# Sums of weight blocks issued as small paced transfers, and mixer steps moved into the middle of products

## The chip, the cores and the metric

One core of a Trainium2 chip runs the whole kernel. The metric is device time in microseconds (us) of one launch. Five engines matter: PE (TensorE, the matrix products), DVE (VectorE), ACT (ScalarE), POOL (GpSimd) and SP (SyncE, which here only issues DMA transfers). The core has 16 DMA engines. The transfers that SP issues and those that POOL issues stand in two queues over the same 16.

## The reference

Two layers over 1040 tokens (16 learned ones and 1024) of width 1024. Each layer has four mixers that share one input projection and one output projection, and a gated MLP with a short causal convolution. Cut to what matters here:

```python
for i in range(DEPTH):
    proj = h @ w_in[i]
    ...
    mix = jnp.concatenate([y_conv, y_swa, y_ret, y_rwkv], axis=-1) @ w_out[i]
    h = layer_norm(ALPHA * h + mix, ln1_g[i], ln1_b[i])
    h = layer_norm(ALPHA * h + conv_glu_ffn(h, ffn_w_up[i], ffn_conv_w[i], ffn_w_down[i]), ln2_g[i], ln2_b[i])

def conv_glu_ffn(h, w_up, conv_w, w_down):
    z = causal_dwconv(h @ w_up, conv_w)
    u, gate = jnp.split(z, 2, axis=-1)
    return (jax.nn.silu(gate) * u) @ w_down
```

## The kernel before

**Stages.** Tokens are cut into four chunks of 256 (the first also holds the 16 learned ones), so there are eight chunk-layers u = 0 to 7: u = 0 to 3 are layer 0, u = 4 to 7 layer 1. A chunk-layer has four stages, called here in(u) (25 blocks of the input projection, 17 in one case), out(u) (8 blocks of the output projection), up(u) and dn(u) (the two halves of the MLP). `all_blocks` writes down their order: out(u), in(u+1), up(u), dn(u), and so on; the position of a block in that list is `AT`, and PE adds one to the semaphore `blk` as each block ends. The last blocks of in(u) are called sq0, sq1, sk and sv.

**Weights.** Every block needs 512 KB of weights, which SP loads into one of five buffers (`slots`), in the order of use (`USES`); a load starts when the block five places earlier has ended, so four loads are ahead of PE. In the same program SP has small transfers that turn rows for the position coding (`turn_retention`, `turn_attention`, `turn_key`), and it takes everything strictly in order.

**Seven products.** From u = 1 on, up(u) is computed in 11 groups (`GROUPS`) of 7 products in place of 8 (Strassen's scheme in Winograd's form, `up_by_seven`). A product is one block of 8 matmuls in the code, each of which appears as two instructions in the trace. Four of the seven use sums of weight blocks. They are built in a DRAM tensor `wsum`, 4 sums for each of 11 groups and each layer, by transfers of POOL alone: 4 plain copies, and 4 transfers that add while they write. The chain for a group is S1 = A21 + A22, S3 = A11 + A21, S2 = A11 + S1, S4 = A12 + S2. SP waits for all sums of a layer before it loads the first of them, `us0_1`, in up(1) for layer 0 and in up(4) for layer 1.

**When the sums are made.** Before, POOL moves 4 or 3 groups with one transfer (`SUM_PARTS`), 2048 or 1536 KB, and issues them back to back, with waits only for the steps of the chain. `copy_blocks(0)` and `add_first(0)` run after the first chunk's `rwkv(0)`, `add_second(0)` and `add_third(0)` after `rwkv(1)`; for layer 1 the first two run after `rwkv(2)`, which lies at the start of up(1), the last two after `rwkv(3)`, at the start of up(2). POOL's arithmetic is only the three small operations per group of `rwkv`.

**Lanes.** While up(u) and dn(u) run, the mixers of chunk u+1 are worked on in two lanes, `rwkv(u+1)` and `side(u+1)`. All engines' programs are Python generators: the main program yields, and `together` then takes one step of each lane. Each of PE, ACT and DVE has its own main program and its own lanes, with the same number of yields; step k of a lane on one engine answers step k or k-1 on another. In a group of seven products, numbered s = 0 to 6, all three engines yield behind s = 1, 3, 5 and 6:

```python
ins.then_inc(S["blk"], 1)
if s in (1, 3, 5, 6):
    yield
```

Results of products go alternately to two banks of PSUM; ACT copies each out (L981, L983), and the product after next needs that copy done (`bank_free`). DVE adds parts of the products and runs the convolution of the group before (`conv`, four calls at s = 0, 0, 1, 2).

Of the kernel before, what the change touches and what calls it, by code (L numbers as in the profile page):

```python
# [7 lines left out]
ALU = mybir.AluOpType  # L8
# [3 lines left out]
DEPTH, D, META, SEQ = 2, 1024, 16, 1024  # L12
TOK = META + SEQ
P = 128
KD = D // P
# [12 lines left out]
NCH = len(CHUNKS)  # L28
# [31 lines left out]
SUM_PARTS = [(0, 4), (4, 8), (8, GROUPS)]  # L60


def up_names(u):
# [114 lines left out]
BLOCKS = all_blocks()  # L178
AT = {key: i for i, key in enumerate(BLOCKS)}
assert len(AT) == len(BLOCKS)  # L180


def by_vector(name):
# [130 lines left out]
def build(nc, x, meta, weights, params, ln_in, ln_rows, consts, tables, out):  # L314
    with ExitStack() as ctx:
# [184 lines left out]
        def _(sp):  # L500
# [27 lines left out]
            for i, (l, which, u, name, q) in enumerate(USES):  # L528
# [11 lines left out]
                        turn_key(u0)  # L540
                if name[:2] == "us":
                    if name == "us0_1" and u == (1, NCH)[l]:
                        done = 16 * len(SUM_PARTS) * (l + 1)
                        sp.wait_ge(S["ws_first"], 2 * done)
                        sp.wait_ge(S["ws_second"], done)
                        sp.wait_ge(S["ws_third"], done)
                    source = weights[l, which] if STEPS7[int(name[-1])][0] == "A" else wsum[l, which[0], which[1]]
                else:
                    source = weights[l, which]
# [21 lines left out]
        def _(g):  # L571
# [32 lines left out]
            def block_of(l, kind, part):  # L604

                g0, g1 = part
                if kind[0] == "A":
                    a = N_IN + KD + {"A11": 0, "A12": 1, "A21": 2, "A22": 3}[kind]
                    return weights[l, a + 4 * g0:a + 4 * (g1 - 1) + 1:4].rearrange("g p w -> p g w")
                return wsum[l, g0:g1, SUMS.index(kind)].rearrange("g p w -> p g w")  # L610

            def copy_blocks(l):

                for part in SUM_PARTS:
                    for kind, first in (("S1", "A21"), ("S3", "A11"), ("S2", "A11"), ("S4", "A12")):
                        g.dma_start(block_of(l, kind, part), block_of(l, first, part)).then_inc(S["ws_copy"], 16)

            def add_first(l):
                g.wait_ge(S["ws_copy"], 16 * 4 * len(SUM_PARTS) * (l + 1))
                for part in SUM_PARTS:  # L620
                    for kind, more in (("S1", "A22"), ("S3", "A21")):
                        g.dma_start(block_of(l, kind, part), block_of(l, more, part), accum_op=ALU.add).then_inc(S["ws_first"], 16)

            def add_second(l):
                g.wait_ge(S["ws_first"], 16 * 2 * len(SUM_PARTS) * (l + 1))
                for part in SUM_PARTS:
                    g.dma_start(block_of(l, "S2", part), block_of(l, "S1", part), accum_op=ALU.add).then_inc(S["ws_second"], 16)

            def add_third(l):
                g.wait_ge(S["ws_second"], 16 * len(SUM_PARTS) * (l + 1))  # L630
                for part in SUM_PARTS:
                    g.dma_start(block_of(l, "S4", part), block_of(l, "S2", part), accum_op=ALU.add).then_inc(S["ws_third"], 16)

            rwkv(0)
            copy_blocks(0)
            add_first(0)
            for u in range(NU):
                if u + 1 < NU:
                    rwkv(u + 1)
                if u == 0:  # L640
                    add_second(0)
                    add_third(0)
                if u == 1:
                    copy_blocks(1)
                    add_first(1)
                if u == 2:
                    add_second(1)
                    add_third(1)
                if u - 1 >= NU - NCH:
                    store(u - 1)  # L650
            store(NU - 1)
# [5 lines left out]
        def _(a):  # L657
# [297 lines left out]
            def ffn(u):  # L955
# [8 lines left out]
                if seven(u):  # L964
                    for g in range(GROUPS):
# [9 lines left out]
                        for s in range(7):  # L975
# [7 lines left out]
                                act(dst[s], src, ACT.Copy).then_inc(S["evA"], 1)  # L983
                            if g and s in (2, 4):
                                silu(2 * g - 2 + (s == 4))
                            if s in (1, 3, 5, 6):
                                yield
                    silu(KF - 2)
                    silu(KF - 1)
# [57 lines left out]
        def _(pe):  # L1047
# [529 lines left out]
            def up_by_seven(u, h):  # L1577
# [5 lines left out]
                for g in range(GROUPS):  # L1583
                    base = AT[u, f"us{g}_0"]
                    for s in range(7):
                        w = next_slot()
                        bank_free(base + s)
                        if g == 0 and s == 1:
                            pe.wait_ge(S["tsum"], 4 * (FAST.index(u) + 1))
                        dst = product_at(u, base, s)  # L1590
                        for e in range(2):
                            for k in range(4):
                                ins = mm(dst[:, e * n:(e + 1) * n], w[:, (4 * e + k) * P:(4 * e + k + 1) * P], moving[s][k],  # L1593
                                         start=s in (0, 1, 5) and e == 0 and k == 0, stop=k == 3, skip_group_check=True)
# [75 lines left out]
        def _(v):  # L1670
# [529 lines left out]
            def up(u):  # L2200
# [16 lines left out]
                if seven(u):  # L2217
                    h = n // 2
                    old, new = slice(2, 2 + h), slice(2 + h, 2 + n)
                    for g in range(GROUPS):  # L2220
                        base, nth, r0 = AT[u, f"us{g}_0"], FAST.index(u) * GROUPS + g, 4 * (g % 2)
                        one, two = raw[:, r0:r0 + 2, :], raw[:, r0 + 2:r0 + 4, :]
                        for s in range(7):
# [19 lines left out]
                            if s in (1, 3, 5, 6):  # L2243
# [217 lines left out]
```

## Time and profile before

| | us |
|---|---|
| median of 3 runs | 3158.23 (3150.69 to 3163.85) |
| the profiled execution, its own time | 3156.53 |
| its span, first to last instruction | 3154.8 |
| PE busy | 3075.7 (97%) |
| DVE busy | 1458.5 (46%) |
| ACT busy | 920.4 (29%) |
| POOL busy | 83.1 (3%) |

The span is the time from the first to the last instruction of the core; the time of the execution is 1.7 us longer. PE is busy nearly always, so that what can be won lies in what PE waits for, and in what PE has to do. A busy PE is not a PE at its peak: matmuls overlap, and the share counts overlapping ones once.

### The profile page before, as it was taken

The page shows a single profiled execution, that of the slowest core. Times are in us where ns is not written, and L with a number is a line of the kernel's source. Part 1 is how long each engine was busy: PE and PEld are TensorE (multiplying, and loading weights), DVE is VectorE, ACT ScalarE, POOL GpSimd, SP SyncE. Part 2 cuts the span into 40 slices and gives each one's busy share as a digit, 9 for nine tenths or more (in the row PEclk, how much of TensorE's full clock was granted, in tenths as well). Part 3 has the DMA queues.
Part 4 walks back from the last instruction along what each step waited for, and adds up shares of the span by engine and source line. Part 5 has one row for each costly group of instructions (what it writes and reads, how often), then busy time and mean ns, then how long its engine had stood idle before and what let it go on. Part 6 is the DMA issues. An engine that isn't in the chain of part 4 may idle for free.

```text
span 3154.8 us, 59938 instructions
## 1 busy us (share of the span) xinstructions
PE 3075.7 (97%) x25404; PEld 2755.6 (87%) x25404; DVE 1458.5 (46%) x3528; ACT 920.4 (29%) x2334; POOL 83.1 (3%) x95
## 2 busy tenths in 40 slices
PE   9998999999889999999999999999999999999998
PEld 7777788889878888988999889988899889998997
DVE  4345552355532555335563355625456163652551
ACT  3323440234411333113341234303243042421320
POOL 0001000001000010000000000000000000000000
PEclk9999999999999999999999999999999999999999
DMA  6699944459994489644666455754558445675883
GB/s 220 208 325 244 218 144 149 152 162 347 358 292 155 153 255 283 224 155 137 217 201 202 152 163 184 257 184 147 174 181 293 154 150 176 211 257 162 276 285 114
DMA packets 194169, 656.09 MB, mean 208 GB/s; under 512 B 19296, under 2 KB 38880, under 8 KB 193648
## 3 DMA queue, kind: packets, MB, share of 16 engines
q1 hardware_dynamic: 169456, 555.78, 53.2%
q0 software_dynamic: 24448, 96.47, 12.0%
q8 instruction: 203, 3.33, 0.4%
q14 instruction: 62, 0.51, 0.0%
HBM read 640.53 MB, written 96.47 MB: 234 GB/s over the span
## 4 chain that ended last, share of the span: by engine, by line
PE 91%; DMA 4%; DVE 3%; ACT 1%; issue 0%; SPq 0%; POOL 0%; DVEq 0%; ACTq 0%
PE psum L1069 33%; PE psum L1593 27%; PE psum L1611 19%; DMA slots<-wsum 2%; PE psum L1063 2%; PE psum L1085 1%; PE psum L1345 1%; DMA slots<-in_weights 1%; PE psum L1370 1%; PE psum L1357 1%; PE psum L1418 1%; PE psum L1296 1%; PE psum L1527 0%; DMA gT<-gT 0%; PE psum L1510 0%
## 5 line engine op out<-in xcount | busy, mean ns | idle before, releaser
L1069 PE MATMUL psum<-hT,slots 128*128 128x256 f32 (+1 forms) x3904 | 887.9, 386 | 2.6 <-ACT hT L677 2.1
L1069 PEld LDWEIGHTS psum<-hT,slots 128*128 128x128 f32 x3904 | 737.8, 190 | 127.6 <-issue 6.4
L1593 PE MATMUL psum<-tsum,slots 128*128 128x128 f32 (+1 forms) x4928 | 609.0, 278 | 25.5 <-ACT raw L983 8.7
L1611 PE MATMUL psum<-gT,slots 128*128 128x256 f32 (+1 forms) x2816 | 617.3, 381 | 2.1 <-DMA slots<-in_weights 2.1
L1593 PEld LDWEIGHTS psum<-tsum,slots 128*128 128x128 f32 x4928 | 577.1, 193 | 42.0 <-issue 21.6
L1611 PEld LDWEIGHTS psum<-gT,slots 128*128 128x128 f32 x2816 | 534.7, 190 | 80.3 <-DMA slots<-in_weights 2.6
L1593 PE MATMUL psum<-hT,slots 128*128 128x128 f32 (+1 forms) x3696 | 454.2, 276 | 10.3 <-DMA slots<-in_weights 8.2
L1593 PEld LDWEIGHTS psum<-hT,slots 128*128 128x128 f32 x3696 | 432.0, 192 | 13.9 <-DMA slots<-in_weights 9.1
L1716 DVE SCALAR_TENSOR_TENSOR hT<-hT,psum 128x256 f32<-128x256 f32 (+2 forms) x128 | 54.0, 423 | 583.7 <-PE psum L1611 476.9
L1069 PE MATMUL psum<-mixT,slots 128*128 128x256 f32 (+2 forms) x1024 | 226.5, 381 | 2.4 <-DMA slots<-in_weights 1.2
L1069 PEld LDWEIGHTS psum<-mixT,slots 128*128 128x128 f32 x1024 | 194.3, 190 | 31.4 <-issue 3.1
L688 ACT ACTIVATE scr<-hT 128x256 f32<-128x256 f32 (+2 forms) x120 | 47.8, 421 | 558.8 <-DVE hT L1734 538.2
L983 ACT ACTIVATE part<-psum 128x256 f32<-128x256 f32 (+1 forms) x231 | 88.3, 382 | 257.1 <-PE psum L1593 257.0
L983 ACT ACTIVATE raw<-psum 128x256 f32<-128x256 f32 (+1 forms) x154 | 58.7, 381 | 208.6 <-PE psum L1593 207.9
L981 ACT ACTIVATE raw<-psum 128x256 f32<-128x256 f32 (+1 forms) x154 | 58.9, 383 | 195.5 <-PE psum L1593 195.5
L2211 DVE TENSOR_SCALAR gT<-raw,par 128x256 f32<-128x256 f32 (+2 forms) x176 | 62.4, 354 | 83.4 <-ACT raw L981 42.9
L2229 DVE TENSOR_TENSOR raw<-raw,part 128x256 f32<-128x256 f32 (+1 forms) x77 | 32.7, 425 | 132.7 <-ACT part L983 132.5
L2215 DVE SCALAR_TENSOR_TENSOR gT<-raw,par,gT 128x256 f32<-128x256 f32 (+2 forms) x176 | 86.5, 492 | 6.3
L2213 DVE SCALAR_TENSOR_TENSOR gT<-raw,par,gT 128x256 f32<-128x256 f32 (+2 forms) x176 | 86.5, 491 | 6.2
L2215 DVE SCALAR_TENSOR_TENSOR tmpG<-raw,par,tmpG 128x256 f32<-128x256 f32 (+2 forms) x176 | 85.8, 487 | 6.3
L2213 DVE SCALAR_TENSOR_TENSOR tmpG<-raw,par,tmpG 128x256 f32<-128x256 f32 (+2 forms) x176 | 85.7, 487 | 6.2
L962 ACT ACTIVATE tmpG<-tmpG 128x256 f32<-128x256 f32 (+2 forms) x176 | 72.8, 413 | 43.0 <-DVE tmpG L2215 42.6
(280 smaller groups left out, 2660.1 us busy)
## 6 DMA issues: line engine op xcount, KB each, us to landing
slots<-in_weights SPq DMA_DIRECT2D x715, 512.0 KB, 3.6
slots<-wsum SPq DMA_DIRECT2D x308, 512.0 KB, 4.4
wsum<-in_weights POOLq DMA_DIRECT2D x24, 2048.0 KB, 18.6
wsum<-in_weights POOLq DMA_DIRECT2D x12, 1536.0 KB, 19.9
wsum<-wsum POOLq DMA_DIRECT2D x8, 2048.0 KB, 18.0
wsum<-wsum POOLq DMA_DIRECT2D x4, 1536.0 KB, 28.7
hT<-in_x SPq DMA_DIRECT2D x8, 512.0 KB, 5.5
out<-prpt POOLq DMA_DIRECT2D x8, 512.0 KB, 5.4
```

The source lines that it names most:

```text
L688: act(sqb[:, m % 3, :n], hT[:, m, t0:t0 + n], ACT.Square).then_inc(S["ln_sq"], 1)
L962: act(tmpG[:, m % 2, :n], tmpG[:, m % 2, :n], ACT.Silu).then_inc(S["g_silu"], 1)
L981: act(dst[s], src, ACT.Identity, scale=-1.0).then_inc(S["evA"], 1)
L983: act(dst[s], src, ACT.Copy).then_inc(S["evA"], 1)
L1063: return pe.transpose(dst, src, ident[:n, :n])
L1069: ins = mm(psum[:, i % 2, :n], lhsT, rhs, start=k == 0, stop=k == len(pairs) - 1)
L1593: ins = mm(dst[:, e * n:(e + 1) * n], w[:, (4 * e + k) * P:(4 * e + k + 1) * P], moving[s][k], start=s in (0, 1, 5) and e == 0 and k == 0, ...
L1611: ins = mm(psum[:, i % 2, :n], w[:, e * P:(e + 1) * P], gT[:, k, first:first + n], start=k == 0, stop=k == KF - 1)
L1716: stt(x, x, ALPHA, psum[:, i % 2, :n], ALU.mult, ALU.add).then_inc(S["evV"], 1)
L2211: k = step(ts(y, src[:, 2:2 + n], par[:, w + 2:w + 3], None, ALU.mult))
L2213: k = step(stt(y, src[:, 1:1 + n], par[:, w + 1:w + 2], y, ALU.mult, ALU.add))
L2215: stt(y, src[:, 0:n], par[:, w:w + 1], y, ALU.mult, ALU.add).then_inc(S["fconv"], 1)
```

## The change

**Sums.** `sum_points` lists positions in the order of blocks and spreads 88 transfers of each layer over them: for layer 0 over in(0), eight blocks of in(1) that come early, out(0), in(1), the blocks of up(0) from the 13th on, dn(0), out(1) and in(2); for layer 1 over dn(u), out(u+1), in(u+2) for u = 1, 2, 3. `weight_sums` goes through 14 waves (`WAVES`); a wave copies group w, makes the first additions of group w-1, S2 of group w-2 and S4 of group w-3, each by one transfer of 512 KB. Before each transfer POOL waits on `blk` until its position has ended, and before some on the transfers of earlier waves. The last point of layer 0 is the block sk of in(2), that of layer 1 the block sk of in(5); the transfer there is S4 of the last group, which also waits for S2 of that group, issued one point earlier (the block sq1). SP's wait ahead of `us0_1` stays, with the new count.

**Lane steps.** PE now yields inside products: after 14, 28 and 42 of the group's 56 matmuls, and after the last. ACT and DVE yield behind s = 0, 2, 4 and 6.

```diff
+def sum_points(l):
+    spare = []
+    for u in (range(2) if l == 0 else range(1, NCH)):
+        for i, (v, name) in enumerate(BLOCKS):
...
+    spare = sorted(set(spare))
+    ops = 8 * GROUPS
+    return [spare[len(spare) * i // ops] for i in range(ops)]
...
-                        done = 16 * len(SUM_PARTS) * (l + 1)
+                        done = 16 * GROUPS * (l + 1)
                         sp.wait_ge(S["ws_first"], 2 * done)
...
-            def add_third(l):
-                g.wait_ge(S["ws_second"], 16 * len(SUM_PARTS) * (l + 1))
-                for part in SUM_PARTS:
-                    g.dma_start(block_of(l, "S4", part), block_of(l, "S2", part), accum_op=ALU.add).then_inc(S["ws_third"], 16)
...
+                for w in range(WAVES):
+                    if 1 <= w <= GROUPS:
+                        yield in_time()
+                        g.wait_ge(S["ws_copy"], 64 * (before + w))
+                        g.dma_start(block_of(l, "S1", w - 1), block_of(l, "A22", w - 1), accum_op=ALU.add, max_dma_last_dim=4096).then_inc(S["ws_first"], 16)
+                        yield in_time()
+                        g.dma_start(block_of(l, "S3", w - 1), block_of(l, "A21", w - 1), accum_op=ALU.add, max_dma_last_dim=4096).then_inc(S["ws_first"], 16)
+                    if 3 <= w:
+                        yield in_time()
+                        g.wait_ge(S["ws_second"], 16 * (before + w - 2))
+                        g.dma_start(block_of(l, "S4", w - 3), block_of(l, "S2", w - 3), accum_op=ALU.add, max_dma_last_dim=4096).then_inc(S["ws_third"], 16)
+                    if w < GROUPS:
+                        for kind, first in (("S1", "A21"), ("S3", "A11"), ("S2", "A11"), ("S4", "A12")):
+                            yield in_time()
+                            g.dma_start(block_of(l, kind, w), block_of(l, first, w), max_dma_last_dim=4096).then_inc(S["ws_copy"], 16)
+                    if 2 <= w <= GROUPS + 1:
+                        yield in_time()
+                        g.wait_ge(S["ws_first"], 32 * (before + min(w, GROUPS)))
+                        g.dma_start(block_of(l, "S2", w - 2), block_of(l, "S1", w - 2), accum_op=ALU.add, max_dma_last_dim=4096).then_inc(S["ws_second"], 16)
+            def sums_until(l, limit):
+                while pending[l] is not None and pending[l] < limit:
+                    g.wait_ge(S["blk"], pending[l] + 1)
+                    pending[l] = next(sums[l], None)
+            sums_until(0, AT[0, "rq0"])
             rwkv(0)
-            copy_blocks(0)
-            add_first(0)
             for u in range(NU):
+                first_up = AT[u, up_names(u)[0]]
+                if u < 2:
+                    sums_until(0, first_up)
+                if 1 < u <= NCH:
+                    sums_until(1, first_up)
                 if u + 1 < NU:
                     rwkv(u + 1)
...
-                            if s in (1, 3, 5, 6):
+                            if s % 2 == 0:
                                 yield
...
+                                if (s, e, k) in ((1, 1, 1), (3, 0, 3), (5, 0, 1)):
+                                    yield
                         ins.then_inc(S["blk"], 1)
-                        if s in (1, 3, 5, 6):
+                        if s == 6:
                             yield
```

The change `s % 2 == 0` stands in ACT's `ffn` and in DVE's `up`; the inner yield and `s == 6` stand in PE's `up_by_seven`.

POOL around the end of `rwkv(0)`, before: the three `tensor_tensor` rows of `rwkv`, then the 18 large transfers of layer 0, then those of `rwkv(1)` (wsum is the DRAM tensor of sums, in_weights the weights).

```order
L592 TENSOR_TENSOR wset<-wset,con 128x512
L616 DMA wsum<-in_weights 128x4x1024 x8
L616 DMA wsum<-in_weights 128x3x1024 x4
L622 DMA wsum<-in_weights 128x4x1024 x4
L622 DMA wsum<-in_weights 128x3x1024 x2
L587 TENSOR_TENSOR wset<-wset,con 128x8x64
```

Now the last transfers of layer 0, ahead of `rwkv(2)` (whose first row is the last here):

```order
L645 DMA wsum<-in_weights 128x1024
L647 DMA wsum<-in_weights 128x1024
L651 DMA wsum<-wsum 128x1024
L659 DMA wsum<-wsum 128x1024
L651 DMA wsum<-wsum 128x1024
L659 DMA wsum<-wsum 128x1024
L651 DMA wsum<-wsum 128x1024
L610 TENSOR_TENSOR wset<-wset,con 128x8x64
```

The large transfers are gone from between the two `rwkv`, and S2 (L659) and S4 (L651) of the last group stand next to each other at the end of in(2).

PE in the first group of up(1), before (L1593 is a product, the other rows are lane steps; x8 is one whole product here):

```order
L1593 MATMUL psum<-hT,slots 128x128 x8
L1593 MATMUL psum<-tsum,slots 128x128 x8
L1277 MATMUL psum<-con,rows 128x64 x32
L1063 MATMUL psum<-con,rows 128x128 x4
L1593 MATMUL psum<-tsum,slots 128x128 x8
L1593 MATMUL psum<-hT,slots 128x128 x8
L1296 MATMUL psum<-rows 64x128 x8
```

and now (L1624 is the product):

```order
L1624 MATMUL psum<-hT,slots 128x128 x8
L1624 MATMUL psum<-tsum,slots 128x128 x6
L1308 MATMUL psum<-con,rows 128x64 x32
L1094 MATMUL psum<-con,rows 128x128 x4
L1624 MATMUL psum<-tsum,slots 128x128 x10
L1624 MATMUL psum<-hT,slots 128x128 x4
L1327 MATMUL psum<-rows 64x128 x8
```

The first lane step has moved from behind the second product into it, two matmuls before its end, and the second into the fourth product.

ACT at the same place, before (L981 and L983 copy products out; L813 to L905 are the first lane step):

```order
L983 ACTIVATE raw<-psum 128x2x128
L981 ACTIVATE raw<-psum 128x2x128
L813 ACTIVATE wset<-psum 128x2x4x64 x2
L818 ACTIVATE wset<-psum 128x2x2x64
L820 ACTIVATE wset<-psum 128x2x2x64
```

and now (L1012 and L1014 copy out; L844 is the first row of the lane step, L936 its last):

```order
L1014 ACTIVATE raw<-psum 128x2x128
L844 ACTIVATE wset<-psum 128x2x4x64 x2
L849 ACTIVATE wset<-psum 128x2x2x64
L851 ACTIVATE wset<-psum 128x2x2x64
L849 ACTIVATE scr<-psum 128x2x2x64
L851 ACTIVATE wset<-psum 128x2x2x64
L936 ACTIVATE prpt<-psum 128x256
L1012 ACTIVATE raw<-psum 128x2x128
```

The lane step has moved ahead of the copy of the second product.

## Rows read from the trace of the kernel before

**Rows 1.** The page, busy time, share of the span and instructions of each engine.
```profile
PE 3075.7 (97%) x25404; PEld 2755.6 (87%) x25404; DVE 1458.5 (46%) x3528; ACT 920.4 (29%) x2334; POOL 83.1 (3%) x95
```

**Rows 2.** The page, the chain of work that ended last, by engine.
```profile
PE 91%; DMA 4%; DVE 3%; ACT 1%; issue 0%; SPq 0%; POOL 0%; DVEq 0%; ACTq 0%
```

**Rows 3.** The chain in order of time: start us, us, what.
```profile
1298.52 75.98 PE psum L1611 x352
...
2012.33 51.81 PE psum L1593 x464
```

**Rows 4.** Waits of PE: us in total, times, longest us.
```profile
PE psum L1593 <- DMA slots<-in_weights: 15.6, 10, 2.1
PE psum L1593 <- DMA slots<-wsum: 10.2, 7, 2.7
...
PE psum L1245 <- DVE Zb L2014: 7.0, 5, 1.4
```

**Rows 5.** Stretches: us, busy us of each engine (instructions), PEclk, DMA share, GB/s.
```profile
220.00:303.00 83.00, 79.76 (x452) 68.07 (x450) 38.52 (x91) 27.59 (x68) 5.91 (x5) 1.00 0.99 243
840.00:928.00 88.00, 68.72 (x485) 64.27 (x485) 35.07 (x88) 13.93 (x40) 6.06 (x5) 0.92 1.04 292
1900.00:2060.00 160.00, 157.51 (x2026) 150.70 (x2025) 98.72 (x237) 63.44 (x163) 1.82 (x2) 1.00 0.70 227
2070.00:2140.00 70.00, 70.00 (x326) 61.18 (x326) 6.76 (x16) 0.42 (x1) 0.00 (x0) 1.00 0.48 153
```

**Rows 6.** Timeline of PE, first rows of up(1), dn(1), up(2), dn(2), up(4), dn(4), up(5), dn(5).
```profile
702.90 1.95 PE L1593 MATMUL psum<-hT,slots 128*128 128x128 f32 x16
...
913.90 3.50 PE L1611 MATMUL psum<-gT,slots 128*128 128x256 f32 x10 [2.08 <-DMA slots<-in_weights]
...
1111.61 1.95 PE L1593 MATMUL psum<-hT,slots 128*128 128x128 f32 x16
...
1298.35 3.83 PE L1611 MATMUL psum<-gT,slots 128*128 128x256 f32 x17
...
1886.00 1.95 PE L1593 MATMUL psum<-hT,slots 128*128 128x129 f32 x16
...
2063.99 3.19 PE L1611 MATMUL psum<-gT,slots 128*128 128x256 f32 x14
...
2261.42 1.95 PE L1593 MATMUL psum<-hT,slots 128*128 128x128 f32 x16
...
2440.98 3.19 PE L1611 MATMUL psum<-gT,slots 128*128 128x256 f32 x14
```

**Rows 7.** The page, GpSimd's queue: packets, MB, share of 16 engines.
```profile
q0 software_dynamic: 24448, 96.47, 12.0%
```

**Rows 8.** Transfers from 2060, 219, 360 us, whole span: count, KB, us to landing.
```profile
slots<-in_weights SPq DMA_DIRECT2D x55, 512.0 KB, 3.4
...
slots<-in_weights SPq DMA_DIRECT2D x21, 512.0 KB, 9.2
...
gT<-gT SPq DMA_DIRECT2D x4, 32.0 KB, 14.1
...
wsum<-wsum POOLq DMA_DIRECT2D x2, 2048.0 KB, 15.8
...
out<-prpt POOLq DMA_DIRECT2D x8, 512.0 KB, 5.4
```

**Rows 9.** Timeline of PE around 300 us: start us, us, and idle before.
```profile
308.40 1.22 PE L1465 MATMUL psum<-rows 64*128 64x128 f32 x8 [8.13 <-ACT prpt L905]
```

**Rows 10.** Timeline of up(4): two PE rows, two ACT rows of a lane.
```profile
1971.54 2.02 PE L1593 MATMUL psum<-tsum,slots 128*128 128x129 f32 x16 [0.86 <-ACT raw L983]
...
1976.76 0.27 PE L1245 MATMUL psum<-Zb,wset 64*64 64x64 f32 x2 [1.42 <-DVE Zb L2014]
...
1942.30 1.28 ACT L928 ACT_TABLE_LOAD   x1
...
1945.41 0.19 ACT L930 ACTIVATE small<-small 128x4 f32<-128x4 f32 x1
```

More of the change, by code:

```diff
@@ L59 @@
 SUMS = ["S1", "S3", "S2", "S4"]
-SUM_PARTS = [(0, 4), (4, 8), (8, GROUPS)]
+WAVES = GROUPS + 3
 def up_names(u):
@@ L180 @@
 assert len(AT) == len(BLOCKS)
+def sum_points(l):
+    spare = []
+    for u in (range(2) if l == 0 else range(1, NCH)):
+        for i, (v, name) in enumerate(BLOCKS):
+            kind = name[:2]
+            if l == 0 and u == 0 and v == 0 and (name in IN_TILES or kind == "ou"):
+                spare.append(i)
+            if l == 0 and u == 0 and v == 1 and name in IN_TILES:
+                spare.append(i)
+            if l == 0 and u == 0 and v == 0 and kind == "up" and int(name[2:]) >= 12:
+                spare.append(i)
+            if (l or u == 0) and v == u and kind == "dn":
+                spare.append(i)
+            if (l or u == 0) and v == u + 1 and kind == "ou":
+                spare.append(i)
+            if (l or u == 0) and v == u + 2 and name in IN_TILES:
+                spare.append(i)
+    spare = sorted(set(spare))
+    ops = 8 * GROUPS
+    return [spare[len(spare) * i // ops] for i in range(ops)]
 def by_vector(name):
@@ L602, in store, with block_of @@
                         g.dma_start(out[0, P * (j - 1):P * j, :], obuf[:, i % 2, :]).then_inc(s_out[i % 2], 16)
-            def block_of(l, kind, part):
-                g0, g1 = part
+            def block_of(l, kind, group):
                 if kind[0] == "A":
-                    a = N_IN + KD + {"A11": 0, "A12": 1, "A21": 2, "A22": 3}[kind]
-                    return weights[l, a + 4 * g0:a + 4 * (g1 - 1) + 1:4].rearrange("g p w -> p g w")
-                return wsum[l, g0:g1, SUMS.index(kind)].rearrange("g p w -> p g w")
@@ L612, in copy_blocks @@
-            def copy_blocks(l):
-                for part in SUM_PARTS:
[L615 to L627, printed above, removed]
-            def add_third(l):
-                g.wait_ge(S["ws_second"], 16 * len(SUM_PARTS) * (l + 1))
-                for part in SUM_PARTS:
-                    g.dma_start(block_of(l, "S4", part), block_of(l, "S2", part), accum_op=ALU.add).then_inc(S["ws_third"], 16)
+                    return weights[l, N_IN + KD + 4 * group + {"A11": 0, "A12": 1, "A21": 2, "A22": 3}[kind]]
@@ new lines, in block_of, with weight_sums, in_time @@
+                return wsum[l, group, SUMS.index(kind)]
+            def weight_sums(l):
+                points, at, before = sum_points(l), 0, GROUPS * l
+                def in_time():
+                    nonlocal at
+                    at += 1
+                    return points[at - 1]
+                for w in range(WAVES):
[17 more added lines that the diff above has]
+                        g.dma_start(block_of(l, "S2", w - 2), block_of(l, "S1", w - 2), accum_op=ALU.add, max_dma_last_dim=4096).then_inc(S["ws_second"], 16)
@@ L634, in _ @@
+            sums = [weight_sums(l) for l in range(DEPTH)]
+            pending = [next(sums[l], None) for l in range(DEPTH)]
+            def sums_until(l, limit):
[3 more added lines that the diff above has]
+            sums_until(0, AT[0, "rq0"])
             rwkv(0)
-            copy_blocks(0)
-            add_first(0)
             for u in range(NU):
+                first_up = AT[u, up_names(u)[0]]
[3 more added lines that the diff above has]
+                    sums_until(1, first_up)
@@ L638, in _ @@
                 if u + 1 < NU:
                     rwkv(u + 1)
[L640 to L648, printed above, removed]
                 if u - 1 >= NU - NCH:
@@ L2242, in up @@
                                 v.wait_ge(S["cadd"], 3 * nth + 3)
-                            if s in (1, 3, 5, 6):
+                            if s % 2 == 0:
                                 yield
```

## The prediction

> **What bounds the kernel now.** I read the page's busy times first: PE is busy for 3075.7 us, 97% of the span [rows 1], so all that PE waits for is below 80 us. The chain of work that ended last says the same from the other side: 91% of it is PE, 4% DMA, 3% DVE [rows 2]. What PE does besides waiting stays, so a change that moves no arithmetic can win some tens of us at most. Third, the waits of PE by name: 25.8 us for weights in `slots`, 15.6 from the plain weights and 10.2 from the sums, all before products of the seven-product groups (L1593) [rows 4]. Fourth, the stretches: where POOL makes sums (220 to 303 us, and 840 to 928 us in up(1)) the DMA engines are busy 0.99 and 1.04 of the time, against 0.70 in the up stage without sums from 1900 us and 0.48 in the down stage from 2070 us [rows 5]. The reader is to see that the sums fill the DMA engines wherever they run, and that they run in the one kind of stage whose own loads already take 0.70. In 840 to 928 us the granted clock falls to 0.92, between its full level of 2.4 GHz and the lower one, while PE pauses between products [rows 5].
>
> Fifth, the stages as wholes, since a wait list misses what follows from a wait (the slower matmuls after it). From the first product of up to the first matmul of dn: up(1) takes 913.90 - 702.90 = 211.0 us, up(2) 186.7, up(4) 178.0, up(5) 179.6 [rows 6]. All four have the same 77 products and the lanes of a chunk with two tiles; up(1) carries in addition two tiles of transposes and up(5) does too, up(2) and up(4) carry none. So up(5) is the measure for up(1), and up(4) for up(2).
>
> **Sums leave up(1) and up(2).** No point of `sum_points` lies there, so I take the whole excess: 211.0 - 179.6 = 31.4 us and 186.7 - 178.0 = 8.7 us [rows 6], together **-40.2**. The listed waits alone would give 25.8 [rows 4], which is the lower bound; the difference is late copies by ACT and matmuls at the lower clock.
>
> **The late turn of the key.** At 308.40 us PE waits 8.13 us for ACT [rows 9]. The cause is a DMA: the turn of sk (`turn_key`, four transfers of 32 KB) takes 14.1 us to land beside the 2048 KB additions [rows 8], and DVE, which works in order, stands behind it. In the change one or two transfers of 512 KB are in flight at that place, both copies. A wait of 8.13 us goes if the turn lands that much sooner, in 6 us. I take **-8.1**; it could be 0 if the small packets still queue as long.
>
> **What the sums cost in their new places.** Queue q0 took 12.0% of 16 engines over the span [rows 7], 379 us in all, 189 us per layer. Layer 1's points lie over three times the way from dn to up, for instance 2063.99 to 2261.42, 197.4 us [rows 6]: 189 / 592 = 0.32 on top of 0.48 [rows 5], 0.80. That is near the 0.70 of a plain up stage, and a block there lasts 16 x 75.98 / 352 = 3.45 us against 16 x 51.81 / 464 = 1.79 us for a product [rows 3], so four loads ahead are 13.8 us there and 7.1 in up. Even a load that takes 9.2 us, as beside the large additions [rows 8], lands in time. Cost 0; the cover is these 13.8 us.
>
> **A new wait: the gate at up(1) and up(4).** SP still waits for all sums of a layer ahead of `us0_1`, and now the last one is issued when sk has ended; call that T. S2 of the last group goes out at T - 3.45 (sq1 ends), S4 waits for it, and only then comes the load. No row shows one addition of 512 KB by itself. Nearest is POOL's other transfer of that size, the output tiles, 5.4 us [rows 8]; below it a quarter of 15.8 us for 2048 KB, 4.0, above it 9.2, a load beside large additions [rows 8]. With 5.4: S2 lands at T + 1.95, S4 at T + 7.35, the load after 3.4 us [rows 8] at T + 10.75. PE needs it after sv and `us0_0`, at T + 3.45 + 1.79 = T + 5.24: a stall of 5.5 us. Behind the waiting SP stand `turn_attention`, `turn_key` and the next loads, eight small transfers and three large ones that otherwise were long issued, and DVE waits for the turns; I add 1.5 and take 7 at each gate, **+14**. Bounds: 3.4 + 8.0 - 3.45 - 5.24 = 2.7 each with 4.0, and 18.9 with 9.2 for all three.
>
> The Trainium skill (DMA: Bandwidth & Descriptors, Anatomy of one DMA) gives a transfer issued from GpSimd a fixed 2.0 us and its bytes over 436 GB/s, an estimate of 3.2 us for 512 KB. By that the stall is 1.1 us in place of 5.5 at each gate and the sum 9 us lower; the 5.4 us of the output tiles speaks for the longer one.
>
> **The lane steps.** Nothing is added on any engine; positions change. On PE the gaps between lane steps were 2, 2, 1 and 2 products, and are now 1.75 each (14 matmuls of 56 in a group). In up(4) the waits at products are 0.86 us (ACT's copy behind a lane's exponentials) and 1.42 us (Zb of DVE, behind its convolution) [rows 10], and the latter is 7.0 us in five stages [rows 4]. DVE now reaches its first step after two convolutions in place of three, but PE too arrives earlier, by a quarter product. Against it stands ACT: its step now comes ahead of the copy of a product that is about to end. PE needs that copy 1.79 us after that end [rows 3], 2.24 us after the first lane step; before it had two products, 3.6 us. A long ACT step such as that of 1942.30 to 1945.6 us, 3.3 us [rows 10], then stalls PE by up to 3.3 + 0.4 - 1.8 = 1.9 us. I take **0**: both are small and opposed. Bounds: -14 (0.86 + 1.42 in six stages) and +25 (1.9 us at each of 13 tiles with such a step).
>
> **Sum**, against the profiled execution's own 3156.53 us (span 3154.8 and 1.7 around it, 1.7 us below the median of the three runs): -40.2 - 8.1 + 14 + 0 = -34.3, which gives **3122.2 us**. The bound for a visible change, 0.5%, is about 16 us.
>
> **Rivals.**
> *Contention moves along.* The transfers in new places slow loads and turns as before; the key's turn stays late and at the gates everything takes 9.2 us. For it: shares reach 0.99 wherever sums run [rows 5]. Against: the rate is a third. Time: 3156.5 - 40.2 + 2 x 18.9 = 3154.
> The Trainium skill (DMA: Bandwidth & Descriptors, Measured) asks for DMAs of 1 MiB and more, which speaks against this change; by its fixed cost four transfers of 512 KB take 12.8 us where one of 2048 KB takes 6.8, an estimate that would push the sums' share in the new places near 1 and so lead to this rival.
> *ACT's steps ahead of the copies cost PE.* All 13 long steps stall by 1.9 us: 3122 + 25 = 3147. For it: the 0.86 us wait of this kind exists already with more slack [rows 10]. Against: only the first two steps of a group have less than 2.5 us.
> *The waves fall behind (slower).* POOL waits inside a wave for earlier transfers; if they run one after another, the last sums are still to be done when SP reaches the gate. Layer 0 has 88 transfers in 702.90 us [rows 6], 8.0 us each. From there every tenth of a us costs 8.8 us at up(1); at 8.6 us, below the 9.2 of a load in full contention [rows 8], it is 53 us: 3175. For it: 9.2 us for 512 KB has been seen. Against: 5.4 us in the same queue, and most points wait for transfers issued three or more points earlier, so they overlap.
> That the change doesn't do what it says is excluded by the order of POOL and PE, where the rows stand moved.
>
> **Numbers.** Forecast 0.67, its own range 3104 to 3142 (the gates' lower bound and the lanes' gain below, 10 us at each gate and some lane cost above); contention moves 0.13; ACT's steps 0.12; waves behind 0.08. Faster by over 0.5% is the forecast and a little of the ACT case, 0.70; the two rivals at 3147 and 3154 are within 0.5%, 0.21; slower is the waves, 0.09. The range, 3102 to 3154, takes in the forecast and both middle rivals.
>
> **What would show it.** Up(1) near 186 us from its first product to dn(1), up(2) near 178, with no wait for `slots` except at the gates. A wait of PE for `slots<-wsum` of some 5 us at the second product of up(1) and of up(4), up(4) growing to 185. No wait of 8 us near 300 us. Up(5) within 2 us of 179.6. The forecast is wrong if the share of DMA in the dn and in stages from 914 us on is near 1, if waits for `slots` appear in them, if up(5) grows by over 3 us, or if the gate's wait is above 15 us.

## The result and the profile after

The changed kernel takes 3131.54 us (median of 5 runs, 3131.06 to 3132.8); the kernel before, on the same chip, 3158.14 (5 runs, 3150.69 to 3163.85). The ratio is 0.9918, 95% interval 0.9902 to 0.9933. The forecast was 3122.2, with a range of 3102 to 3154: faster was right, but 26.6 us came of some 34.

The page of the changed kernel first: busy times, the share of GpSimd's queue q0, and the chain of work that ended last by engine.

```profile
PE 3070.0 (98%) x25404; PEld 2753.3 (88%) x25404; DVE 1461.6 (47%) x3528; ACT 919.7 (29%) x2334; POOL 154.8 (5%) x223
...
q0 software_dynamic: 26496, 96.48, 12.6%
...
PE 94%; DVE 3%; ACT 2%; DMA 1%; issue 1%; SPq 0%; POOL 0%; DVEq 0%; ACTq 0%; POOLq 0%
```

Against [rows 1, 2, 7] POOL is busy 72 us longer with 128 more transfers to issue, and its share of the chain stays 0%; the sums move the same 96.5 MB; DMA's part of the chain falls from 4% to 1%. The two stretches of [rows 5] in which sums ran (columns as there):

```profile
220.00:303.00 83.00, 83.00 (x479) 71.01 (x477) 46.16 (x112) 28.51 (x73) 10.31 (x15) 1.00 0.75 221
840.00:928.00 88.00, 88.00 (x603) 82.78 (x602) 34.40 (x86) 13.49 (x39) 1.62 (x3) 1.00 0.74 247
```

The DMA share is 0.75 and 0.74 in place of 0.99 and 1.04, and PE is busy throughout at the full clock. What is left are PE's waits (us in total, times, longest):

```profile
PE psum L1624 <- DMA slots<-wsum: 14.1, 2, 7.3
PE psum L1624 <- ACT raw L1012: 8.6, 8, 3.4
...
PE psum L1624 <- ACT part L1014: 4.6, 3, 2.4
PE psum L1624 <- ACT raw L1014: 3.3, 5, 0.7
```

Against [rows 4] the waits for plain weights are gone (15.6 us), those for sums are 2 in place of 7 and yet 14.1 us in place of 10.2, and the waits for ACT's copies of products (`raw` and `part`) are 16.5 us in place of 9.9. By stage the timeline of PE tells more than the waits. First rows of up(1), dn(1), up(2), dn(2), up(4), dn(4):

```profile
690.03 1.95 PE L1624 MATMUL psum<-hT,slots 128*128 128x128 f32 x16
...
884.39 5.78 PE L1644 MATMUL psum<-gT,slots 128*128 128x256 f32 x26
...
1080.10 1.95 PE L1624 MATMUL psum<-hT,slots 128*128 128x128 f32 x16
...
1258.35 3.83 PE L1644 MATMUL psum<-gT,slots 128*128 128x256 f32 x17
...
1851.90 1.95 PE L1624 MATMUL psum<-hT,slots 128*128 128x129 f32 x16
...
2039.06 8.15 PE L1644 MATMUL psum<-gT,slots 128*128 128x256 f32 x37
```

Differences of such first rows, in us, for every stage that changed by more than 0.3 (and up(5), which the forecast used):

| stage | before | after | difference | forecast |
|---|---|---|---|---|
| in(0) | 177.9 | 176.6 | -1.3 | 0 |
| in(1) and up(0) | 277.3 | 265.6 | -11.7 | -8.1 |
| up(1) | 211.0 | 194.4 | -16.6 | -31.4 + 7 |
| dn(1) | 78.0 | 76.0 | -2.0 | 0 |
| up(2) | 186.7 | 178.2 | -8.5 | -8.7 |
| up(3) | 186.9 | 192.8 | +5.9 | 0 |
| up(4) | 178.0 | 187.2 | +9.2 | +7 |
| up(5) | 179.6 | 179.8 | +0.2 | 0 |
| up(7) | 141.6 | 142.1 | +0.5 | 0 |

They sum to -24.3, with 0.2 more in up(6) to -24.1; the spans differ by 3154.8 - 3130.9 = 23.9. Three things are to be explained: the gates cost more than forecast, up(1) came out 5 us longer even without its gate, and up(3) grew.

**The gate.** The chain of waits through up(1)'s start (start, us, what):

```profile
675.95 7.35 PE psum L1100 x34
683.30 0.28 issue
683.59 5.59 DMA wsum<-wsum
689.18 0.02 issue
689.21 0.02 POOLq L650
689.22 0.54 issue
689.76 5.37 DMA wsum<-wsum
...
695.21 3.56 DMA slots<-wsum
```

S2 of the last group takes 5.59 us, S4 behind it 5.37, the load 3.56: the forecast's chain. PE's rows at both gates:

```profile
698.82 2.93 PE L1624 MATMUL psum<-tsum,slots 128*128 128x128 f32 x12 [6.83 <-DMA slots<-wsum]
...
1861.17 2.95 PE L1624 MATMUL psum<-tsum,slots 128*128 128x129 f32 x12 [7.32 <-DMA slots<-wsum]
```

The stall is 6.83 and 7.32 us, not 5.5. And it goes on after the stall. Stretches around the first gate (columns of [rows 5]):

```profile
694.00:698.80 4.80, 0.00 (x0) 0.00 (x0) 0.00 (x0) 0.00 (x0) 0.00 (x0) 0.79 0.56 168
698.80:702.00 3.20, 3.19 (x18) 2.96 (x20) 2.25 (x6) 0.00 (x0) 0.00 (x0) 0.50 0.70 217
702.00:706.00 4.00, 4.00 (x54) 3.88 (x51) 2.15 (x8) 2.32 (x8) 0.00 (x0) 0.79 0.84 298
706.00:710.00 4.00, 3.91 (x92) 3.44 (x91) 0.73 (x2) 0.81 (x3) 0.00 (x0) 1.00 0.93 350
```

While PE stood still the granted clock fell to its lower level, 1.2 GHz (0.50); PE then ran 3.2 us at 0.50 and 4.0 at 0.79, a loss of 1.6 + 0.8 = 2.4 us, which makes 9.2 us with the stall. At the second gate the lower level ended sooner behind the stall:

```profile
1861.00:1865.00 4.00, 3.83 (x40) 3.61 (x42) 2.28 (x6) 0.00 (x0) 0.00 (x0) 0.60 0.65 193
```

4 us at 0.60, the first 0.17 of them still in the stall, lose 1.5 us. With the stall of 7.32 that makes 8.8 of the 9.2 us by which up(4) grew.

**Up(3).** ACT's lane step (start us, us, operation):

```profile
1524.76 1.08 ACT L844 ACTIVATE wset<-psum 128x512 f32<-128x512 f32 x2 [1.35 <-PE psum L1308]
...
1526.97 1.28 ACT L959 ACT_TABLE_LOAD   x1
...
1529.44 0.19 ACT L961 ACTIVATE small<-small 16x4 f32<-16x4 f32 x1
1529.54 0.62 ACT L1014 ACTIVATE part<-psum 128x256 f32<-128x256 f32 x2
```

and PE's three waits in that stage:

```profile
1469.38 1.13 PE L1624 MATMUL psum<-hT,slots 128*128 128x128 f32 x8 [1.12 <-ACT raw L1012]
...
1530.04 1.19 PE L1624 MATMUL psum<-hT,slots 128*128 128x128 f32 x4 [2.45 <-ACT part L1014]
...
1633.71 2.02 PE L1624 MATMUL psum<-hT,slots 128*128 128x128 f32 x16 [1.15 <-ACT raw L1012]
```

For 4.87 us, from 1524.76 to 1529.63, ACT works on a lane step: copies of heads, a table load and exponentials. Only then does it copy the products out; PE stood still for 2.45 us. That is the rival on ACT's steps, seen once at full size, not 13 times. Before the two shorter waits, too, a lane row of ACT stands ahead of the copies; there ACT itself had waited for DVE, 1.86 and 3.04 us.

### The profile page after: what moved, and what is told of

The parts are those of the page before. It is cut to its first block, busy times and chain, and to the rows that moved or that the text cites. A ratio compares the mean times of both kernels' runs of the same rounds, so it can differ in the third digit from the quotient of the medians.

```text
span 3130.9 us, 60132 instructions
## 1 busy us (share of the span) xinstructions
PE 3070.0 (98%) x25404; PEld 2753.3 (88%) x25404; DVE 1461.6 (47%) x3528; ACT 919.7 (29%) x2334; POOL 154.8 (5%) x223
## 4 chain that ended last, share of the span: by engine, by line
PE 94%; DVE 3%; ACT 2%; DMA 1%; issue 1%; SPq 0%; POOL 0%; DVEq 0%; ACTq 0%; POOLq 0%
PE psum L1100 34%; PE psum L1624 29%; PE psum L1644 20%; PE psum L1094 2%; PE psum L1116 1%; PE psum L1376 1%; PE psum L1388 1%; PE psum L1401 1%; PE psum L1327 1%; PE psum L1449 1%; PE psum L1558 1%; DMA wsum<-wsum 1%; PE psum L1541 0%; ACT prpt L959 0%; ACT hT L708 0%
## 5 line engine op out<-in xcount | busy, mean ns | idle before, releaser
L1624 PE MATMUL psum<-tsum,slots 128*128 128x128 f32 (+1 forms) x4928 | 602.4, 276 | 17.5 <-DMA slots<-wsum 14.1
L1624 PEld LDWEIGHTS psum<-tsum,slots 128*128 128x128 f32 x4928 | 576.4, 193 | 20.3 <-DMA slots<-wsum 14.5
L1624 PE MATMUL psum<-hT,slots 128*128 128x128 f32 (+1 forms) x3696 | 473.6, 278 | 13.7 <-ACT raw L1012 8.6
L1624 PEld LDWEIGHTS psum<-hT,slots 128*128 128x128 f32 x3696 | 438.5, 192 | 29.7 <-issue 26.0
L1100 PEld LDWEIGHTS psum<-mixT,slots 128*128 128x128 f32 x1024 | 194.4, 190 | 29.8 <-issue 1.5
L1014 ACT ACTIVATE part<-psum 128x256 f32<-128x256 f32 (+1 forms) x231 | 88.5, 384 | 250.5 <-PE psum L1624 250.3
L1014 ACT ACTIVATE raw<-psum 128x256 f32<-128x256 f32 (+1 forms) x154 | 59.0, 383 | 186.7 <-PE psum L1624 185.8
L1012 ACT ACTIVATE raw<-psum 128x256 f32<-128x256 f32 (+1 forms) x154 | 59.1, 384 | 170.4 <-PE psum L1624 169.8
L655 POOL DMA_DIRECT2D wsum<-in_weights x88 | 47.9, 562 | 904.5 <-PE psum L1644 500.6
```

What stands on the lines that cost most here:

```text
L655: g.dma_start(block_of(l, kind, w), block_of(l, first, w), max_dma_last_dim=4096).then_inc(S["ws_copy"], 16)
L1012: act(dst[s], src, ACT.Identity, scale=-1.0).then_inc(S["evA"], 1)
L1100: ins = mm(psum[:, i % 2, :n], lhsT, rhs, start=k == 0, stop=k == len(pairs) - 1)
```

## The experiments

Reading alone leaves open whether gate and lanes are what they seem, whether small transfers or new places won the time, and which engine's lane places matter. Every kernel ran beside the kernel before on the same chip, and nothing of the computation is left out in any.

**1. The sums end eight points earlier.** The change, with the last points taken from the list, so that S4 has landed when SP comes to the gate:

```diff
-    spare = sorted(set(spare))
+    spare = sorted(set(spare))[:-8]
```

> The changed kernel with the last eight positions taken off the list of points in each layer, so that the last sum is issued some eight blocks (27 us) before the up stage. Theory (the gate costs what up(4) shows, 9 us at each of two gates): no wait for the sums at the second product of up(1) and up(4), up(4) back to 178, up(1) at 185, in all 18 us less than the changed kernel, 3113 us. Rival (the gate only shows a wait that another would take over, the turns of attention or the loads behind them): up(4) stays above 183 and the time above 3122.

3112.35 us, ratio to before 0.9867 (0.9852 to 0.9881). Up(1) falls from 194.36 to 185.18 us, up(4) from 187.16 to 178.17; no wait for `slots<-wsum` is left. The second product of up(1) starts 1.78 us after the first:

```profile
689.80 1.95 PE L1624 MATMUL psum<-hT,slots 128*128 128x128 f32 x16
691.58 1.50 PE L1624 MATMUL psum<-tsum,slots 128*128 128x128 f32 x12
```

So the gates cost 9.2 and 9.0 us, and the waves' ends are the reason. Eight points fewer cost next to nothing elsewhere: only in(5) is longer, by 0.3 us. Up(3) takes 191.6 us, 1.2 less than in the change: of its three waits the first, 1.12 us, does not occur here.

**2. The old lane steps.** The change, with the yields of all three engines back behind s = 1, 3, 5, 6:

```diff
-                                if (s, e, k) in ((1, 1, 1), (3, 0, 3), (5, 0, 1)):
-                                    yield
...
-                        if s == 6:
+                        if s in (1, 3, 5, 6):
                             yield
```

(and `s % 2 == 0` back to `s in (1, 3, 5, 6)` in ACT and DVE).

> The changed kernel with the paced sums as they are and the lane steps back where they were on PE, ACT and DVE. Theory (the moved steps cost, since a long ACT step now stands ahead of the copy of a product that has ended): up(3) from 192.8 back to 186.9, up(5) and up(6) 0.2 shorter each, in all 6 to 8 us less than the changed kernel, 3124 us. Rival (the moved steps win elsewhere what up(3) loses, and my stage table hides it): 3131 or more.

3127.57 us, 0.9915 (0.9900 to 0.9930). Up(3) goes back to 186.91 us to the hundredth, so the lane steps cost those 5.9; the other stages differ by -0.5 to +1.8, the most in up(1), where the stall at the gate is 8.36 us in place of 6.83.

**3. The new lane steps alone**, in the kernel before.

```diff
-                            if s in (1, 3, 5, 6):
+                            if s % 2 == 0:
                                 yield
```

(ACT and DVE; PE's inner yields likewise.)

> The kernel before with the moved lane steps alone, the large transfers as they were. Theory: 7 us more than before, up(3) 192.8, up(5) 179.8; up(1) and up(2) unchanged within 2 us, as they are held by loads. Rival (the moved steps are what shortened up(1)): up(1) below 200.

3163.2 us, 1.0026 (1.0016 to 1.0037): a small loss, seen also here as 191.65 us in up(3). That profile's wait for the key near 300 us is 5.86 us, with the same large transfers as before's 8.13 beside it.

**4. Small transfers at the old places.** The kernel before, 11 parts of one group, still back to back (and `max_dma_last_dim` as in the change):

```diff
-SUM_PARTS = [(0, 4), (4, 8), (8, GROUPS)]
+SUM_PARTS = [(g, g + 1) for g in range(GROUPS)]
```

> The kernel before with its transfers cut to 512 KB each but issued back to back at the old places. Theory (the place decides, not the size): the same within 10 us as before, up(1) above 205, DMA share near 1 in it, and the late turn of the key near 300 us still there. Rival (the size decides, smaller transfers let loads through): up(1) below 190 and no 8 us wait near 300 us, 3130 or less.

3150.37 us, 0.9989 (0.9979 to 1.0000): next to nothing. Up(1) takes 210.2 us, as before; up(2) takes 181.9 in place of 186.7.

**5. Large transfers at new places.** The kernel before, layer 1's sums held back until dn(1) and dn(2), still 2048 KB and back to back:

```diff
+                if u == 2:
+                    g.wait_ge(S["blk"], AT[1, "dn0"])
+                    copy_blocks(1)
+                    add_first(1)
+                if u == 3:
+                    g.wait_ge(S["blk"], AT[2, "dn0"])
+                    add_second(1)
+                    add_third(1)
```

(and the calls behind `rwkv(2)` and `rwkv(3)` out).

> The kernel before with layer 1's large transfers moved as they are: copies and first additions from the start of dn(1), the second and third additions from the start of dn(2), with no pacing and no smaller size. Theory (the place decides): up(1) 185 or below, up(2) below 182 and dn(1) at 76, in all about 35 us less than before, with at most some us lost to late turns ahead of up(2) and up(3). Rival (large transfers stop the loads wherever they run, and only pacing helps): waits for weights in dn(1) to in(4), and the sum of the stages from 703 us on shorter by less than 15 us.

3122.1 us, 0.9901 (0.9882 to 0.9921). Up(1) is 186.10 us in place of 211.0 and dn(1) 75.98, with the DMA engines filled in dn(1) by the sums. One stretch of each, the old place in experiment 4, then dn(1) in experiment 5:

```profile
840.00:928.00 88.00, 67.89 (x451) 60.91 (x452) 28.57 (x71) 11.41 (x33) 12.68 (x15) 0.96 1.05 298
```

```profile
889.00:965.00 76.00, 76.00 (x354) 66.96 (x353) 9.45 (x23) 1.50 (x4) 5.12 (x7) 1.00 0.93 353
```

At 1.05 in up(1) PE loses 20 us of 88, as it lost 19 at 1.04 with large transfers [rows 5]; at 0.93 in dn(1) it loses none, with 2048 KB transfers. These transfers run on through in(3), and there too PE loses nothing, although the share is 0.98:

```profile
1010.00:1050.00 40.00, 40.00 (x187) 35.23 (x186) 26.92 (x61) 17.29 (x35) 2.52 (x2) 1.00 0.98 250
```

In(3) takes 91.24 us as before. So in up(1) the place decides, and a full share alone does not: a block of in(3) lasts 91.24 / 25 = 3.65 us, about twice a product of up(1). The loads issued in that stretch land in 9.3 us in the median, which is less than four such blocks (14.6 us) and more than the 7.1 us that the prediction has for four products. The last of these transfers is issued at 1087.35 us, inside up(2); there one load of sums took 13.28 us on the chain, PE waited 4.18 us, and up(2) stayed at 184.6 where the waves bring 178. Whether the size has a part in that is not shown. Layer 0's sums, and with them the additions beside the key's turn near 300 us, were not moved here.

**6. Early sums and old lane steps**, the edits of 1 and 2 together.

> The changed kernel with the sums ending eight blocks earlier and the lane steps back at their old places. Theory (the two costs are independent): 18.5 + 5 us less than the changed kernel, 3107 us, up(3) 186.9, up(1) 185, up(4) 178. Rival (without the gate's pause the old lane steps lose something that the pause hid): 3112 or more.

3106.9 us, 0.9848 (0.9830 to 0.9866). Up(3) 186.91, up(4) 177.97, up(1) 185.93. Gate and lanes are separate costs.

**7. The input-tile step in two.** In up(1) PE still waits 3.36 us for ACT in experiment 1. The rows are already in the change (ACT, then PE, then the clock behind the wait):

```profile
821.78 2.88 ACT L708 ACTIVATE hT<-psum,ln_in_cols 128x128 f32<-128x128 f32 x8
824.52 0.42 ACT L1012 ACTIVATE raw<-psum 128x256 f32<-128x256 f32 x1
```

```profile
825.08 2.43 PE L1624 MATMUL psum<-hT,slots 128*128 128x128 f32 x16 [3.36 <-ACT raw L1012]
```

```profile
825.00:829.00 4.00, 3.92 (x24) 3.95 (x25) 1.20 (x3) 2.30 (x4) 0.00 (x0) 0.69 0.14 40
829.00:835.00 6.00, 6.00 (x52) 6.00 (x51) 1.38 (x5) 3.12 (x11) 0.00 (x0) 0.92 0.65 216
```

The edit is to experiment 6, with the matching extra yields in PE and DVE:

```diff
+                    if j >= 5 and k == 3:
+                        yield
                 ins.then_inc(S["in_hT"], 1)
```

> As the run with early sums and old lane steps, and in up(1) the step in which ACT writes an input tile (eight operations, 2.9 us) is cut in two steps of four. Theory (up(1) stands 5.4 us above up(5) because this step stands ahead of a product's copy and PE stops, after which its clock is low for some us): up(1) 181, in all 4 us less than that run, 3103 us. Rival (the 5.4 us are other work of the input tiles): up(1) stays at 185.

3110.12 us, 0.9859 (0.9838 to 0.9881), no gain. Up(1) does fall by 3.3 to 182.64, so the step did stand there; but up(0) grows by 6.0, where PE now waits for DVE's part of another tile:

```profile
425.34 1.97 PE L1096 MATMUL psum<-con,hT 128*128 128x128 f32 x8 [4.52 <-DVE hT L1734]
```

**8. Only ACT's steps back.** Experiment 1, with ACT's yields behind s = 1, 3, 5, 6 and PE's and DVE's as in the change:

```diff
-                            if s % 2 == 0:
+                            if s in (1, 3, 5, 6):
                                 yield
```

> The changed kernel with the sums ending eight blocks earlier, and only ACT's lane steps back at their old places, PE's and DVE's as in the change. Theory (the loss in up(3) comes from ACT's step standing ahead of the copy): up(3) back to 187.5 or less, the time 3107 us. Rival (it comes from PE's or DVE's new places): up(3) stays at 191.6.

3099.14 us, 0.9825 (0.9807 to 0.9842), 8 us better than experiment 6. So ACT's new places are what cost, and those of PE and DVE together win: up(2), up(4) and up(5) are 1.0 to 1.1 us shorter than in 6, up(1) 4.7.

**9. The input-tile step in two, again**, on experiment 8 and for the last tiles alone (`j >= 7`), with the extra yield in ACT and PE and, unlike experiment 7, none in DVE.

> Early sums, old positions of ScalarE's lane steps, and ScalarE's input-tile step split in two for the last products alone. Theory (the 2.9 us input-tile step ahead of a product's copy is what up(1) still loses; the first split harmed only because it reached the products in up(0) that VectorE feeds late): up(1) 181.2 -> about 179.5, in(1) and up(0) unchanged at 265.6, total about 3097.5. Rival (in up(1) the cost is the loads that the step triggers, not its length): up(1) stays at 181, total 3099.

3099.94 us, 0.9827 (0.9807 to 0.9847), and up(1) 181.14: no gain. The long wait was already 1.57 us in experiment 8, where the step begins 0.23 us after a product's start (811.56 and 811.33) in place of 1.97 (813.42 and 811.45 in experiment 6). There ACT's row ahead of the step (L913) waited 1.22 us for DVE, in place of 4.16. The split leaves 1.50 of the wait. The theory was wrong on what up(1) still loses; why it remains 2.7 us above up(5) in experiment 8 was not followed further.

**10. DVE's steps back too**: only PE's places are those of the change.

> Early sums, lane steps of ScalarE and VectorE at the old positions, only TensorE's at the new. Theory (the 1 us per up stage that ScalarE's undone positions won comes from VectorE's step standing early): up(4) goes back from 176.9 to about 178, up(1) from 181.2 to about 182 to 186, total about 3105. Rival (it comes from TensorE's lane steps standing later in their group): up(4) stays at 176.9, total about 3099.

3129.21 us, 0.9921 (0.9904 to 0.9938). Neither answer: up(4) is 182.79 us, worse than either. PE's lane step now comes before DVE has made what it reads. That left open whether PE's places are worth anything.

**11. Only DVE's steps new**: experiment 6, with DVE's yields as in the change.

```diff
-                            if s in (1, 3, 5, 6):
+                            if s % 2 == 0:
                                 yield
```

> Early sums, lane steps of TensorE and ScalarE at the old positions, only VectorE's at the new ones. Theory (VectorE's yields at the even products are what won 1 us per up stage, TensorE's places don't matter): up(4) 176.9, total about 3099. Rival (TensorE's steps must stand later too, so that what they read from VectorE is there): up(4) 178 as with all lanes old, total about 3107. A third: the pair out of step, up(4) over 180, as with only TensorE's at the new ones.

3093.43 us (4 runs, 3092.89 to 3093.88), 0.9812 (0.9795 to 0.9828): the fastest of all. Half of the first theory holds: DVE's yields are what won. The other half, that PE's places don't matter, does not: PE's new places cost. The same lane step in up(4), PE's row that reads `Zb`, in experiments 6, 10 and 8, one fence each:

```profile
1927.32 0.27 PE L1276 MATMUL psum<-Zb,wset 64*64 64x64 f32 x2 [1.41 <-DVE Zb L2045]
```

```profile
1937.93 0.31 PE L1276 MATMUL psum<-Zb,wset 64*64 64x64 f32 x2 [2.30 <-DVE Zb L2047]
```

```profile
1921.18 0.27 PE L1276 MATMUL psum<-Zb,wset 64*64 64x64 f32 x2 [0.99 <-DVE Zb L2047]
```

In experiment 11 no wait for `Zb` is left; the only one in up(4) is ACT's copy:

```profile
1913.92 2.02 PE L1624 MATMUL psum<-tsum,slots 128*128 128x129 f32 x16 [0.86 <-ACT raw L1014]
```

| lane places, sums early | PE | DVE | ACT | up(3) | up(4) | up(5) | median |
|---|---|---|---|---|---|---|---|
| experiment 6 | old | old | old | 186.9 | 178.0 | 179.6 | 3106.9 |
| experiment 1 | new | new | new | 191.6 | 178.2 | 179.8 | 3112.4 |
| experiment 8 | new | new | old | 187.5 | 176.9 | 178.5 | 3099.1 |
| experiment 10 | new | old | old | 187.7 | 182.8 | 182.8 | 3129.2 |
| experiment 11 | old | new | old | 186.1 | 176.0 | 177.6 | 3093.4 |

So of the three lane edits DVE's is worth 2.0 us in up(4) (178.0 to 176.0), PE's costs 0.9 on top of it (176.9) and 4.8 without it, and ACT's costs 1.3 (178.2 against 176.9) and 4.1 in up(3). In the change they nearly cancel outside up(3), which is why its profile shows little of any of them. Three of the eight combinations were not run, ACT's new places alone among them, so ACT's cost is known only beside the new places of the other two.

## Why the prediction was right, and where it was off

**Sums leave up(1) and up(2): right for up(2), too large for up(1).** Up(2) gave 8.5 of 8.7. For up(1) "up(5) is the measure" failed: without the gate up(1) is 185.2 us (experiment 1), not 179.6, so the term is 25.8, not 31.4. Most of the difference is the 3.36 us wait behind ACT's input-tile step and the lower clock behind it (0.69 for 4 us, 0.92 for 6, a loss of 1.7), together 5.1. The wait was there before as well, 2.96 us long; I had counted PE's transposes in both stages and not looked at what ACT does with them.

**The late turn of the key: right in cause, too small.** The 8.13 us wait is gone and so are 3.6 us more. The stretch behind it, before, shows why:

```profile
308.00:316.00 8.00, 7.60 (x32) 5.80 (x32) 4.27 (x11) 0.79 (x5) 3.23 (x3) 0.60 0.91 183
```

8 us at 0.60, less the 0.4 of them in which PE still stood, lose some 3.0 us: the clock again. With a wait of 0.51 us for ACT's `vbuf` at 289.46 us, which is gone too, that is 11.6 of the 11.7 us. None of the nine profiles with paced sums has the wait for the key, and all four with the sums at the old place have it. But the 8.13 us themselves are no fixed price: with the same transfers there the wait is 5.86 us in the profile of experiment 3 and 2.50 in that of experiment 5 (whose in(1) and up(0) take 270.5 us, not 277.3), and with small ones back to back 2.66 in experiment 4. How long PE waits for the turn beside the additions differs from profile to profile, with the same instructions of all engines up to there; a term read from one profile held the size of that one.

**Sums in their new places cost 0: right.** All dn, out and in stages that take sums are within 0.3 us of before or shorter, and the contention rival has no row for it. The loads land in 4.1 us over the whole span, `slots<-in_weights` below, more than the 3.6 before and far from the 9.2 of [rows 8]; an addition of 512 KB from `wsum` takes 7.5 in the median, and 5.37 where it is the last one (issues: KB each, us to landing).

```profile
slots<-in_weights SPq DMA_DIRECT2D x715, 512.0 KB, 4.1
...
wsum<-wsum POOLq DMA_DIRECT2D x44, 512.0 KB, 7.5
```

**The gate: right in mechanism and links, too small.** In up(1) each link was within 0.2 us of the 5.4, 5.4 and 3.4 taken; what was mis-sized is the rest. The stall was 6.8 in place of 5.5, since the links do not join: 0.28 us pass from the end of sq1 to S2, 0.58 from S2 to S4 (0.02 + 0.02 + 0.54 in the chain), 0.08 to the load, together with the links' own 0.3 the missing 1.3. In up(4) the stall was 7.3, and there S2 itself took 6.4 us. And the 1.5 added for turns and loads was in the rows lower clock, 2.4 us at the first gate and 1.5 at the second. That makes some 9 in place of 7 at each. The Trainium skill (DMA: Bandwidth & Descriptors, Anatomy of one DMA) gives 3.2 us for a transfer of 512 KB issued from GpSimd, an estimate by its fixed cost and rate. By that estimate the stall is 1.4 us (the prediction's 1.1 lets S4 start before sk has ended). The traces disagree, with 5.37 us for an addition from DRAM to DRAM that is alone in POOL's queue and 6.8 for the stall. The rule of the Trainium skill on transfers of 1 MiB and more (the same page, Measured) would have led to the contention rival. The traces do not agree: experiments 4 and 5 show that in up(1) the place decides, and the change's own stages with 512 KB transfers in them are no longer than before.

**The lane steps: 0 was wrong by 6.8.** Up(3) grew by 5.9 and up(5), up(6) and up(7) by 0.9 together. The step that failed is "only the first two steps of a group have less than 2.5 us", with long steps taken as 3.3 us: the 4.87 us step of up(3) is the second of its group. Behind that place stand 12 matmuls until PE needs the copy, 12 x 1.79 / 8 = 2.7 us (so by the prediction's own numbers only the first step has less than 2.5); 4.87 + 0.4 - 2.7 = 2.6 us, near the 2.45 measured. The rest of the 5.9 is the two shorter waits and the lower clock. The mechanism is that of the rival *ACT's steps ahead of the copies*, which priced it at 25 us over 13 tiles; it came once. And "both are small and opposed" was right as a sum (experiments 6 and 1, up(4): 178.0 and 178.2) and hid three terms.

**The waves fall behind** did not happen: with eight points fewer (experiment 1) the sums are still in time.

Taken together: up(1)'s base +5.6, gates +4.4, lanes +6.8, against it -4.9 for the key and in(0) and -2.0 in dn(1), where the wait for slots at its start went too: +9.9, and with 0.2 in up(2) the 10.1 by which -24.1 misses -34.3 (to rounding). Terms that came out worse by 17 us and better by 7 partly cancel, so the total is nearer than its terms.

## What to carry to other kernels

Background transfers cost by where they run: put them under stages whose own loads leave room, and let the last link of their chain land before the first reader asks, since a gate at a stage's start is a stall of the whole chain. Price a stall of PE as the stall and, where the granted clock falls, the slower matmuls behind it. When lane steps of several engines are moved together, try each engine alone. In this kernel it paid to let the engine that produces (DVE) come early and the one that consumes (PE) not, and a step on the engine that frees PSUM (ACT) did better behind the copy than ahead of it.

## What the runs showed that was not expected

The lower clock behind a pause. Five pauses are in the rows above: 8.13 us cost 3.0 us more, 6.83 cost 2.4, 7.32 cost 1.5, 3.36 cost 1.7, and 2.45 in up(3) cost 1.6:

```profile
1530.00:1534.00 4.00, 3.96 (x71) 3.70 (x72) 1.77 (x7) 1.86 (x3) 0.00 (x0) 0.61 0.14 57
```

That is 4 us at 0.61. The three waits of up(3), 1.12 + 2.45 + 1.15, less a wait of 0.66 us for ACT's copy that the stage had before, are 4.1 us; with the 1.6 that makes 5.7 of its 5.9 us. But the price does not go by the length of the pause alone, as 6.83 and 7.32 show, and not every pause has it: in experiment 11 PE waits 2.02 us in up(1), and runs at the full clock behind it:

```profile
813.74 2.02 PE L1624 MATMUL psum<-tsum,slots 128*128 128x128 f32 x16 [2.02 <-ACT raw L1014]
```

```profile
813.70:820.00 6.30, 6.26 (x54) 6.15 (x55) 2.43 (x7) 4.47 (x12) 0.00 (x0) 1.00 0.63 212
```

An addition of 512 KB from DRAM to DRAM, with no other transfer of POOL in flight, took 5.37 us, where the load of the same size right behind it took 3.56.
